# A decoder layer on eight cores: the pooling's running sums issued by GpSimd instead of VectorE

**Trace summary.** One profiled execution on the slowest core, in us unless ns is written; L12 is line 12 of the kernel. 1 busy time (PEld: TensorE's weight loads), 2 busy tenths in 40 slices (PEclk: granted clock), 3 DMA queues, 4 the chain that ended last, 5 costly groups with the idle time before them and its releaser, 6 DMA issues.

```text
span 2399.1 us, 34357 instructions; the slowest of 8 cores (2377.8 to 2399.1 us)
## 1 busy us (share of the span) xinstructions
PE 2260.5 (94%) x11345; PEld 1125.0 (47%) x11504; DVE 1339.7 (56%) x1807; ACT 605.2 (25%) x1079; POOL 177.0 (7%) x273
## 2 busy tenths in 40 slices
PE   4899988989897999999999999999999999989997
PEld 2566653444444666444444444444444444434443
DVE  2222556757646888652256889753245788652213
ACT  3201341212541113341132102341133111441012
POOL 1121100100010120300010000200000000000001
PEclk9999999999999999999999999999999999999999
DMA  8799673632346795722271222442222112241222
GB/s 126 111 158 219 116 131 69 129 102 71 123 75 136 138 213 125 190 97 80 66 229 63 82 75 71 131 155 71 75 71 71 60 60 84 54 140 60 86 73 73
DMA packets 146456, 255.48 MB, mean 106 GB/s; under 512 B 22384, under 2 KB 93424, under 8 KB 146288
## 3 DMA queue, kind: packets, MB, share of 16 engines
q0 software_dynamic: 96464, 93.71, 22.8%
q1 hardware_dynamic: 49824, 159.57, 20.6%
HBM read 233.54 MB, written 65.08 MB: 124 GB/s over the span
## 4 chain that ended last, share of the span: by engine, by line
PE 90%; DMA 3%; DVE 2%; issue 2%; ACT 2%; SPq 0%; POOL 0%; ACTq 0%; DVEq 0%; POOLq 0%
PE bank L678 87%; PE bank L726 2%; DVE hT L895 1%; DMA wr<-ffn_w_up 1%; DMA wr<-w_in 1%; PE bank L734 1%; DMA wfold<-lnT 1%; DMA posb<-pos 0%; ACT sq L771 0%; ACT L783 0%; ACT rst L783 0%; ACT diag L826 0%; DVE lnT L1022 0%; SPq L1110 0%; DVE x L935 0%
## 5 line engine op out<-in xcount | busy, mean ns | idle before, releaser
L678 PE MATMUL bank<-hT,wr 128*128 128x512 bf16 (+1 forms) x7102 | 1419.5, 360 | 75.1 <-DVE hT L895 43.2
L678 PEld LDWEIGHTS bank<-hT,wr 128*128 128x128 bf16 x7200 | 705.8, 98 | 784.6 <-issue 95.9
L678 PE MATMUL bank<-actT,wr 128*128 128x512 bf16 (+1 forms) x3128 | 617.9, 357 | 4.9 <-ACT lnT L846 2.7
L915 DVE TENSOR_TENSOR actT<-bank,tmpf 128x512 bf16<-128x512 f32 (+1 forms) x396 | 251.4, 635 | 581.6 <-PE bank L678 535.2
L998 DVE SCALAR_TENSOR_TENSOR cacc<-ub,wh,cacc 128x1024 f32<-128x1024 bf16 (+1 forms) x424 | 530.3, 1281 | 0.0
L798 ACT ACTIVATE tmpf<-bank 128x512 f32<-128x512 f32 (+1 forms) x396 | 217.9, 551 | 1200.6 <-PE bank L678 1198.6
L678 PEld LDWEIGHTS bank<-actT,wr 128*128 128x128 bf16 x3168 | 308.3, 97 | 308.8 <-issue 5.5
L935 DVE SCALAR_TENSOR_TENSOR x<-bank,x 128x512 f32<-128x512 f32 (+1 forms) x288 | 182.1, 633 | 250.6 <-PE bank L678 246.4
L771 ACT ACTIVATE sq<-x 128x512 bf16<-128x512 f32 (+1 forms) x288 | 152.5, 575 | 135.4 <-DVE x L935 112.9
L895 DVE SCALAR_TENSOR_TENSOR hT<-x,vecs_sb,rst 128x512 bf16<-128x512 f32 (+1 forms) x216 | 138.4, 689 | 15.7 <-ACT rst L786 15.7
L1100 POOL DMA_DIRECT2D outT<-x x72 | 38.7, 542 | 1159.6 <-DVE x L904 1157.4
(11 more groups left out here) (63 smaller groups left out, 606.7 us busy)
## 6 DMA issues: line engine op xcount, KB each, us to landing
wr<-wc_ffn_g SPq DMA_DIRECT2D x56, 512.0 KB, 3.8
wr<-wc_ffn_u SPq DMA_DIRECT2D x56, 512.0 KB, 4.5
wr<-wc_ffn_d SPq DMA_DIRECT2D x48, 512.0 KB, 3.7
x<-xT POOLq DMA_DIRECT2D x48, 256.0 KB, 17.2
outT<-x POOLq DMA_DIRECT2D x48, 256.0 KB, 4.6
wr<-ffn_w_gate POOLq DMA_DIRECT2D x23, 512.0 KB, 13.5
wr<-ffn_w_up POOLq DMA_DIRECT2D x23, 512.0 KB, 14.5
wc_ffn_g<-wr SPq DMA_DIRECT2D x20, 512.0 KB, 6.8
```

The source lines that it names most:

```text
L678: ins = pe.matmul(bank(u)[:, 0:n], lhsT=l, rhs=r, start=(i == 0), stop=(i == len(pairs) - 1))
L915: dve.tensor_tensor(out=actT[:, a["fl"], sl], in0=bank(a["u2"])[:, 0:n], in1=tmpf[a["t"] % NTMP][:, 0:n], op=ALU.mult).then_inc(s_ac, mark ...
```

**Old kernel.**

| what | before |
|---|---|
| timed runs | 2796.13, 2771.93, 2404.67 us |
| profiled execution, its own time | 2400.64 us |
| its span, slowest core | 2399.1 us (cores 2377.8 to 2399.1) |
| TensorE matmuls busy | 2260.5 us (94%) |
| VectorE busy | 1339.7 us (56%) |
| ScalarE busy | 605.2 us (25%) |
| GpSimd busy | 177.0 us (7%) |
| mean granted TensorE clock | 0.978 to 0.982 |

**Computes.**

```python
h = rmsnorm(x, mix_norm)
proj = h @ w_in                         # (tokens, 1024) @ (1024, 1536)
a, g, p = proj[..., :512], proj[..., 512:1024], proj[..., 1024:]
u = a * sigmoid(g)
u = silu(layernorm(causal_depthwise_conv(u, conv_dw, conv_dw_b)))   # width 31
conv_out = u @ conv_pw
# p: 4 groups of 128 channels, trailing mean over 2, 4, 8 and 16 tokens, minus p
mixed[gi] = (cs[gi] - lag(cs[gi], w)) / min(pos, w) - p[gi]         # w = 2, 4, 8, 16
pool_out = concat(mixed[gi] @ pool_w[gi]) * pool_scale
x = x + concat(conv_out, pool_out) @ w_out
```

**Modification.** The additions of the `pool` step move from VectorE's program to GpSimd's. GpSimd waits for `pb`, for the history of the sub-tile before, for its own last addition, and, at the second addition of a group, for VectorE's `mixed` of the group before, which still reads the buffer. VectorE keeps the step at the same place in its list: it waits for the last sum of the group, scales it and subtracts `p`. The list of steps stays as it is.

```diff
+    def pool_sum(g, lvl):
+        return psc[(g * (g + 1) // 2 + lvl) % 2]
...
             elif k == "pool":
                 g = a["c"]
-                L = 16 + n
-                src, sh = pb[:, g, :], 1
-                dve.wait_ge(s_p, at("p", (j, s, g)))
-                i = sub_no[(j, s)]
-                if i:
-                    dve.wait_ge(s_ph, at("ph", sub_list[i - 1]))
-                else:
-                    dve.wait_ge(s_setup, at("setup", "p0"))
+                L, sh, i = 16 + n, 2 ** (g + 1), sub_no[(j, s)]
+                src = pool_sum(g, g)
                 if j:
                     dve.wait_ge(s_mm, at("mm", ("out", j - 1, len(WIDTHS[j - 1]) - 1)))
-                for lvl in range(g + 1):
-                    if lvl:
-                        dve.wait_ge(s_ps, at("ps", (j, s, g, lvl - 1)))
-                    dst = psc[(g * (g + 1) // 2 + lvl) % 2]
-                    dve.tensor_tensor(out=dst[:, sh:L], in0=src[:, sh:L], in1=src[:, 0:L - sh], op=ALU.add
-                                      ).then_inc(s_ps, mark("ps", (j, s, g, lvl)))
-                    src, sh = dst, 2 * sh
                 dve.wait_ge(s_ps, at("ps", (j, s, g, g)))
                 dve.scalar_tensor_tensor(out=mixed[:, g, sl], in0=src[:, 16:L], scalar=1.0 / sh, in1=pb[:, g, 16:L],
                                          op0=ALU.mult, op1=ALU.subtract).then_inc(s_mx, mark("mx", (j, s, g)))
...
+            elif k == "pool":
+                g, i = a["c"], sub_no[(j, s)]
+                L = 16 + cols(j, s)[1]
+                src, sh = pb[:, g, :], 1
+                pool.wait_ge(s_p, at("p", (j, s, g)))
+                if i:
+                    pool.wait_ge(s_ph, at("ph", sub_list[i - 1]))
+                else:
+                    pool.wait_ge(s_setup, at("setup", "p0"))
+                for lvl in range(g + 1):
+                    if lvl or g:
+                        pool.wait_ge(s_ps, at("ps", (j, s, g, lvl - 1) if lvl else (j, s, g - 1, g - 1)))
+                    if lvl == 1:
+                        pool.wait_ge(s_mx, at("mx", (j, s, g - 1)))
+                    dst = pool_sum(g, lvl)
+                    pool.tensor_tensor(out=dst[:, sh:L], in0=src[:, sh:L], in1=src[:, 0:L - sh], op=ALU.add
+                                       ).then_inc(s_ps, mark("ps", (j, s, g, lvl)))
+                    src, sh = dst, 2 * sh
```

**Effect.** Slower: a run takes 0.78% more time than it did.

The changed kernel took 2420.34 us (median of 5 runs, 2418.89 to 2421.74); the kernel before took 2396.10, 2403.47 and 2404.67 us. The time is 1.0078 of the time before, 95% interval 1.0057 to 1.0100: slower, within 2%. Two more executions of the kernel before took 2771.93 and 2796.13 us, as runs do in which one die shows a lower clock, and all ratios leave such runs out.

The account below looks back on a forecast made before the run. The prediction took TensorE to bound the kernel (90% of the chain that ended last). No gain from VectorE, plus about 4 us in three or four places, +14 us on 2404.67 us, gave 2418 us, range 2398 to 2452 us.

Parts of the forecast that it names:

- No gain from VectorE's freed time: VectorE loses 90 additions, some 58 us, nearly all off the path, so no gain was booked.
- VectorE is held for a longer chain, and TensorE waits for hT: In a tile's last sub-tile the next feed-forward's hT waits behind pooling of 16.5 us instead of 11.7 us.
- the hold: VectorE waiting in order for one sub-tile's pooling on GpSimd, forecast about 5 us longer.
- GpSimd's addition at 1.4 us: Pooling additions on GpSimd assumed at twice VectorE's 0.70 us, bounded by one and four times; ten take 14 us.
- The first sub-tiles are absorbed by the banks: In the first sub-tile of a tile the six banks should absorb the longer pooling.
- Late weight issues: The weight issue of 721.14 us moves behind GpSimd's sums; TensorE already waited for that load at 737.82 us.
- at about 4 us in three or four such places the sum is +14 us: Places where TensorE waits for late hT or weights, about 4 us each, +14 us on 2404.67 us.
- The rival of 2500 us: Additions and VectorE's instructions block each other at SBUF, an addition takes 2.8 us; slower by over 2%, chance 0.15.
- 19 us less 10 us in nine sub-tiles: Rival's sum: VectorE held about 19 us longer per sub-tile, banks hide some 10 us; nine bring about 95 us.

**Why the prediction was right or wrong, term by term.**

The change costs time: nothing is gained by taking work off VectorE, which was not on the path, while GpSimd's sums make TensorE wait longer, and TensorE also works at the lower clock for longer. Timed on the chip, the changed kernel is at 1.0078 of the time before. The places below are stretches between two fixed weight loads of TensorE, in us on the mean of the 8 cores in one profile of each kernel; tiles are counted 1 to 4.

- **No gain from VectorE's freed time: right.** VectorE worked 52 us less and TensorE's waits grew.
- **VectorE is held for a longer chain, and TensorE waits for hT, the normalised input of the next feed-forward: right for two of the four tiles.** The prediction priced the hold at 5 us; one sub-tile's pooling took 14.9 us instead of 11.3 us in tile 3 (core 4), 3.6 us more. TensorE's wait for hT went from 2.4 us to 4.9 us in tile 3 and 4.7 us in tile 4; in tiles 1 and 2 it did not grow. When VectorE kept the sums but made four idle additions more, the same wait of 4.9 us and the same tile 3 (50.8 us, changed 50.9, before 47.3) came out, with no sum on GpSimd. When in the changed kernel VectorE took group 3 behind the hT, tile 3 fell back to 47.3 us, tile 4 from 79.0 to 75.6 us (before 72.9) and the ratio from 1.0078 to 1.0050.
- **GpSimd's addition at 1.4 us: too high.** It took 1.06 us and 0.20 us to its next link, and 1.57 us when it began beside one of VectorE's scalings.
- **The first sub-tiles are absorbed by the banks: nearly right.** TensorE waited for the glu product ub 3.6 us in three places, which the sum did not have.
- **Late weight issues: right in kind, and wrong in where.** The prediction took the weight issue at 721.14 us, in tile 2, as one of its equal places of about 4 us. Tile 2 lost 1.9 us. TensorE stood there 9.7 us for the load in front of it already before the change, a row that the prediction did not read, and the wait for the late load grew only from 0.4 to 1.5 us. The larger loss lay in tile 1, 8.4 us and 2.4 us behind it. With GpSimd adding in tiles 3 and 4 alone, tile 1 went back from 129.6 to 121.1 us and the ratio to 1.0048. Of the 5.2 us by which TensorE's waits grew in tile 1, 3.2 us were for weight loads and 1.9 us for ub. With VectorE's sums left as before, and only GpSimd's weight issues made to wait for VectorE's pooling steps, the ratio was 1.0016; how the rest divides between the earlier issues and conflicts at SBUF is open.
- **The step that failed: "at about 4 us in three or four such places the sum is +14 us", taken as the whole cost.** It counts only time in which TensorE stands. As such it is about right: TensorE's waits grew by 14.8 us. But it puts the clock at nothing, without a reason, and the work took 26.1 us longer; the 11 us between, an estimate by difference, are work at 1.2 instead of 2.4 GHz (mean granted clock 0.981 before, 0.975 after). In tile 3 the wait grew by 2.4 us and the stretch by 3.6 us; in tile 4 the waits by 3.1 us (2.2 for hT, 0.8 for ub) and the stretch by 6.1 us. Nor were the places equal: 10.8 us in tile 1 and behind it, 1.9 in tile 2, 3.6 in tile 3, and 9.4 in tile 4 and behind it.
- **That 2418 us lies so close to 2420.34 us is in part luck.** It was added to 2404.67 us, the highest of the three runs of the kernel before that the ratio uses (2396.10, 2403.47, 2404.67 us). The ratio of 1.0078 is 19 us on that base, not 14.
- **The rival of 2500 us: the mechanism is there, the size is not.** Its own terms, 19 us less 10 us in nine sub-tiles, give 81 us and not 95. The conflict at SBUF made GpSimd's worst addition 1.58 us and not 2.8 us, and VectorE's first convolution tap beside an addition in tile 3 took 1.57 us instead of 0.81 us. Sums on GpSimd that nobody waited for still cost 1.0098: beside them VectorE's own additions took up to 1.12 us instead of 0.70 us, and in tile 1, where the weight issues also stood behind them, the stretch took 130.6 us.

Stated outright, the main cause: on GpSimd the pooling of a sub-tile takes longer (3.6 us in tile 3), the weight issues stand behind them and VectorE's instructions beside them are slowed, so TensorE waits 14.8 us more and works at the lower clock for longer, 11 us by the estimate above. Of the 26.1 us, 10.8 lie in tile 1 and behind it and go with GpSimd's sums in tiles 1 and 2; about 7 go with the hold in front of hT in tiles 3 and 4; about 6 are the rest of tile 4 and the last stretch, of which 0.8 us is the wait for ub and the remainder clock, below; 1.9 us in tile 2 can't be told from chance. The timed ratios put the first two at about 0.003 each (1.0048 and 1.0050 without them), but their intervals overlap that of 1.0078, so this division rests on the stretches.

**What to carry to other kernels.**

Work that moves to a slower engine while the old engine still waits for it in order saves nothing when the old one is not the bottleneck: price the length of the chain up to the next thing that the bottleneck needs, not the busy time. Look at what else the new engine does in its list, here weight issues, and at how long the old engine's instructions take beside it. Waits of TensorE cost more here than their idle time (14.8 us of 26.1), so a sum of idle times alone was too small. And look at the whole row of waits in a place: where the bottleneck already stands for something else, as in tile 2, a late transfer costs little.

**What the hardware showed that was not expected.**

The same wait can cost TensorE different amounts. In tile 4 it stands 3.54 us for diag, the convolution weights that ScalarE prepares, before and after, and then runs the same 32 matmuls. Each pair of lines gives the matmuls and the granted clock (right behind the brackets) of the 8 us from there:

```profile
1843.33 7.09 PE L678 MATMUL bank<-ub,diag 128*128 128x512 bf16 x32 [3.54 <-ACT diag L826]
```

```profile
1843.00:1851.00 8.00, 7.67 (x36) 1.00 0.00 0
```

```profile
1853.06 8.77 PE L681 MATMUL bank<-ub,diag 128*128 128x512 bf16 x32 [3.54 <-ACT diag L829]
```

```profile
1853.00:1861.00 8.00, 7.94 (x29) 0.79 0.00 1
```

7.09 us became 8.77 us, and the granted clock went from 1.00 to 0.79. All eight cores of the changed kernel have 8.77 us. But core 4 of the kernel before has it too, so the sums on GpSimd are not needed for it.

The same happens in the last stretch, from the output of tile 4 to the last feed-forward: TensorE's waits are 2.83, 4.27 and 8.65 us before and 2.83, 4.26 and 8.65 us after, and the stretch takes 117.6 and 120.9 us. The granted clock behind the wait of 2.83 us, before and after:

```profile
2084.00:2088.00 4.00, 3.14 (x14) 1.00 0.00 0
```

```profile
2099.50:2103.50 4.00, 3.90 (x11) 0.57 0.02 4
```

All four kernels in which GpSimd adds in tiles 3 and 4 have 120.7 to 120.9 us there on the mean of the cores; the four in which it doesn't have 117.5 to 118.0 us. In these, 26 of 32 cores lie at 116.9 to 117.4 us and the other six at 119.4 to 120.6 us. The work there is the same, the waits are the same and GpSimd adds nothing by then, so the 3.3 us are the clock; why it comes out one way or the other was not isolated by a run and stays open.
